# Own stage of a hybrid trunk kernel: token tiles in two buffers, squares taken a block later, parameter loads moved, drains left out

**Trace summary.** How to read it: one execution, slowest core, us unless ns; L and a number is a source line. 1 busy time by engine, 2 the same in 40 slices (tenths; PEclk the granted TensorE clock), 3 DMA queues, 4 the chain that set the end, 5 groups by cost and what they waited for, 6 DMA issues and landing times. The chain is left out here.

```text
span 1016.6 us, 12588 instructions; the slowest of 8 cores (986.6 to 1016.6 us)
## 1 busy us (share of the span) xinstructions
PE 892.8 (88%) x4506; PEld 736.1 (72%) x4506; DVE 526.5 (52%) x1192; ACT 417.9 (41%) x707; POOL 277.9 (27%) x274
## 2 busy tenths in 40 slices
PE   3789998469999999999999579889888889897998
PEld 3667787347888888888888448778677668686786
DVE  2569654283333444333343442856756865851691
ACT  3564644363334433333434332443343444352440
POOL 2201490310001100000110046475475484520000
PEclk9777887679999999999999855899899999899788
DMA  6945568363144232423422292424344453314931
GB/s 160 290 135 206 181 190 248 126 202 109 67 143 135 74 125 105 146 85 129 131 74 84 100 254 75 87 56 108 82 96 115 87 120 89 66 22 162 340 139 42
DMA packets 64581, 131.76 MB, mean 130 GB/s; under 512 B 5848, under 2 KB 36312, under 8 KB 61032
## 3 DMA queue, kind: packets, MB, share of 16 engines
q1 hardware_dynamic: 60568, 117.41, 38.3%
q0 software_dynamic: 3952, 13.55, 4.6%
HBM read 96.14 MB, written 34.80 MB: 129 GB/s over the span
## 5 line engine op out<-in xcount | busy, mean ns | idle before, releaser
L818 POOL TENSOR_TENSOR ke_x_rest<-key_xT,ke_x_lead 128x1024 fp32r<-128x1024 f32 x16 | 38.4, 2402 | 299.1 <-ACT ke_x_lead L919 299.1
L1597 ACT ACTIVATE at_probs<-at_st 128x512 f32<-128x512 f32 (+1 forms) x96 | 49.8, 526 | 161.7 <-PE at_st L1466 99.3
L1466 PE MATMUL at_st<-at_q,at_k 67*128 67x64 f32 (+7 forms) x512 | 105.6, 343 | 8.7 <-DVEq L1706 8.5
L113 PE MATMUL ow_blk<-ow_w_rest,ow_x_lead 128*128 128x512 f32 (+1 forms) x176 | 77.5, 440 | 33.0 <-DVE ow_w_rest L507 33.0
L1692 DVE TENSOR_REDUCE at_chunk_max<-at_s 128x1 f32<-128x512 f32 x96 | 64.9, 689 | 79.4 <-PE at_s L1436 53.1
L1483 PE MATMUL at_o<-at_probs,at_v 128*66 128x64 f32 (+3 forms) x512 | 97.2, 328 | 2.4 <-issue 2.4
L1466 PEld LDWEIGHTS at_st<-at_q,at_k 67*128 67x128 f32 (+1 forms) x512 | 84.6, 210 | 16.7 <-DVEq L1706 10.9
L507 DVE SCALAR_TENSOR_TENSOR ow_w_rest<-ow_w_raw,gain,ow_w_lead 128x512 fp32r<-128x512 f32 (+1 forms) x88 | 62.4, 768 | 40.9 <-ACT ow_w_lead L423 40.6
L1483 PEld LDWEIGHTS at_o<-at_probs,at_v 128*66 128x66 f32 x512 | 63.7, 154 | 18.9 <-issue 9.4
L114 PE MATMUL ow_blk<-ow_w_lead,ow_x_lead 128*128 128x512 f32 (+1 forms) x176 | 76.4, 434 | 0.0
L115 PE MATMUL ow_blk<-ow_w_lead,ow_x_rest 128*128 128x512 f32 (+1 forms) x176 | 75.9, 431 | 0.0
(11 more groups left out here) (377 smaller groups left out, 2152.0 us busy)
## 6 DMA issues: line engine op xcount, KB each, us to landing
ow_w_raw<-in_w_own SPq DMA_DIRECT2D x40, 512.0 KB, 5.8
me_w_raw<-in_w_mix SPq DMA_DIRECT2D x10, 1024.0 KB
key_xT<-in_xT SPq DMA_DIRECT2D x16, 512.0 KB, 4.9
ke_x_tok<-in_x SPq DMA_DIRECT2D x16, 512.0 KB
key_w<-in_w_key SPq DMA_DIRECT2D x24, 256.0 KB, 4.2
scratch_fv<-ke_fv_out SPq DMA_DIRECT2D x16, 264.0 KB, 3.3
scratch_mv<-ke_mv_out SPq DMA_DIRECT2D x16, 264.0 KB, 2.2
at_v<-scratch_fv SPq DMA_DIRECT2D x4, 1056.0 KB, 7.6
```

The source lines that it names most:

```text
L113: nc.tensor.matmul(out, v[0](k), w[1](k), start=first and k == 0, stop=False)
L818: pool.tensor_tensor(x_rest[:, t % 2, :, :], xT[:, t % 2, :, :], x_lead[:, t % 2, :, :].bitcast(F32), ALU.subtract).then_inc(x_split, 1)
L1466: ins = nc.tensor.matmul(out, k[0:f, ks].bitcast(F32), q[0:f, qs].bitcast(F32), start=True, stop=not diagonal)
L1597: nc.scalar.activation(probs[:, n % RING, 0:cols], st_ps[n % ST][:, 0:cols], ACT.Exp).then_inc(probs_ready, 1)
```

**Timings so far.**

| | us |
|---|---|
| time, median of 3 runs (lowest, highest) | 1011.63 (1008.27, 1013.02) |
| the profiled execution, its own time | 1018.34 |
| span in the profile, slowest core (fastest core) | 1016.6 (986.6) |
| TensorE matmul busy | 892.8 (88%) |
| VectorE busy | 526.5 (52%) |
| ScalarE busy | 417.9 (41%) |
| GpSimd busy | 277.9 (27%) |
| TensorE idle for `ow_w_rest`, whole own stage | 33.0 |
| TensorE idle at the start of the key stage, for `ke_w_rest` | 13.4 |

**Reference program.**

```python
h = rmsnorm(x, norm_g)          # x * rsqrt(mean(x*x) + eps) * g
proj = h @ w_in                 # 1024 -> 7080 columns
# cq, ckv, kpe, fq, fk, fv, ff, s5u, three gates, three merge gates
q = rmsnorm(cq, q_a_norm) @ w_q_up
...
dt = jnp.exp(log_dt)[:, None]   # parameters of the state-space layer
mag = jnp.exp(lr * dt)
a_re, a_im = mag * jnp.cos(li * dt), mag * jnp.sin(li * dt)
...
return x + merged @ w_out
```

**Modification.**

`TOK_AT` is 5: the two token tiles are fetched right behind the weights of piece 5 (before: piece 3), into two buffers. The two halves of the transposed x have a semaphore each, where ScalarE waited for both. Squares, mean, root and reciprocal (`norm_x`) stand behind the splits of block 1, where they stood ahead of them. The state-space parameters (seven transfers, about 1.1 MB, four of them 256 KB each) are issued when 8 pieces have been split, where they were issued at once. `KEY_FROM` is 12, it was 10. All four blocks are closed with `no_gpsimd_drain=True`.

```diff
--- before.py
+++ after.py
@@ -165,12 +165,12 @@
     PER = KD // RB
     NPC = PER * NBLK
     FIRST_GATE, FIRST_MIX = 2, 5
-    KEY_FROM = NPC - 2 * (KEY_AHEAD + 2) - 8
+    KEY_FROM, TOK_AT = 3 * PER, PER + 1
     with ExitStack() as ctx:
         m = Mem(nc, ctx, "ow")
         xT = m.sb("xT", [P, KD, OWN])
         x_lead, x_rest = (m.sb(f"x_{n}", [P, KD, OWN], F32R) for n in ("lead", "rest"))
-        x_tok = m.sb("x_tok", [P, D])
+        x_tok = m.sb("x_tok", [P, OT, D])
         square = m.sb("square", [P, D], BF16)
         stat = m.sb("stat", [P, 3, OT])
         gain = keep["gain"]
@@ -203,7 +203,8 @@
         t_ps = [m.ps(f"t{i}", [P, 4, P]) for i in range(2)]
         up_ps = [m.ps(f"up{i}", [P, CH]) for i in range(2)]
 
-        x_in, gain_in, tok_in, up_in, consts = m.sems("x_in", "gain_in", "tok_in", "up_in", "consts")
+        gain_in, up_in, consts = m.sems("gain_in", "up_in", "consts")
+        x_in, tok_in = ([m.sem(f"{n}_in{i}") for i in range(2)] for n in ("x", "tok"))
         w_in = [m.sem(f"w_in{i}") for i in range(RING)]
         squared, mean_ready, root_ready, rstd_ready = m.sems("squared", "mean_ready", "root_ready", "rstd_ready")
         x_leads, x_split, w_leads, w_split, up_leads, up_split = m.sems("x_leads", "x_split", "w_leads", "w_split",
@@ -235,7 +236,7 @@
             half, lo = divmod(part * RB, KD // 2)
             return (a["w_cq"][half] if blk == 0 else a["w_own"][2 * (blk - 1) + half])[:, lo:lo + RB, :]
 
-        with nc.Block() as block:
+        with nc.Block(no_gpsimd_drain=True) as block:
             @block.sync
             def _(sp):
                 sp.dma_start(gain[:, :], a["norm_g"]).then_inc(gain_in, 16)
@@ -244,12 +245,11 @@
                         sp.wait_ge(w_split, n - RING + 1)
                     if n < 2:
                         ks = slice(n * KD // 2, (n + 1) * KD // 2)
-                        sp.dma_start(xT[:, ks, :], a["xT_own"][:, ks, :]).then_inc(x_in, 16)
+                        sp.dma_start(xT[:, ks, :], a["xT_own"][:, ks, :]).then_inc(x_in[n], 16)
                     sp.dma_start(w_raw[:, n % RING, :, 0:widths[n // PER]], source(n)).then_inc(w_in[n % RING], 16)
-                    if n == RING - 1:
+                    if n == TOK_AT:
                         for t in range(OT):
-                            sp.wait_ge(squared, t)
-                            sp.dma_start(x_tok[:, :], a["x_own"][t]).then_inc(tok_in, 16)
+                            sp.dma_start(x_tok[:, t, :], a["x_own"][t]).then_inc(tok_in[t], 16)
                     if n == 2 * RING:
                         sp.dma_start(up_raw[:, :, :], a["w_q_up"]).then_inc(up_in, 16)
 
@@ -265,14 +265,15 @@
                 for dst, name in ((pos_i[:, :], "positions"), (inv[:, :], "inv_freq"), (gain_cq[:, :], "gain_cq"),
                                   (gain_f[:, :], "fox_q_norm"), (gain_m[:, :], "mla_q_norm")):
                     pool.dma_start(dst, a[name]).then_inc(small_in, 16)
-                for dst, name in ((lr[:, :], "s5_lr"), (li[:, :], "s5_li"), (dt[:, :], "s5_log_dt"), (b1[:, :, :], "s5_b_ri"),
-                                  (b2[:, :, :], "s5_b_ir"), (c1, "s5_c_ri"), (c2, "s5_c_ir")):
-                    pool.dma_start(dst, a[name]).then_inc(params_in, 16)
                 pool.memset(zeros[:, :], 0.0).then_inc(consts, 1)
                 pool.memset(ident[:, :], 0.0).then_inc(consts, 1)
                 pool.wait_ge(consts, 2)
                 pool.affine_select(out=ident[:, :], in_=ident[:, :], compare_op=ALU.not_equal, fill=1.0,
                                    base=0, pattern=[[-1, P]], channel_multiplier=1).then_inc(consts, 1)
+                pool.wait_ge(w_split, 2 * PER)
+                for dst, name in ((lr[:, :], "s5_lr"), (li[:, :], "s5_li"), (dt[:, :], "s5_log_dt"), (b1[:, :, :], "s5_b_ri"),
+                                  (b2[:, :, :], "s5_b_ir"), (c1, "s5_c_ri"), (c2, "s5_c_ir")):
+                    pool.dma_start(dst, a[name]).then_inc(params_in, 16)
                 st = Steps(pool, par_ready)
 
                 def powers():
@@ -303,7 +304,7 @@
                         st.then(pool.tensor_tensor(pi[:, :, STEP - d], W(2), W(4), ALU.add))
                     wide = lambda x: x.unsqueeze(2).to_broadcast([P, GROUPS, GC])
 
-                    ta, tb = (x_tok[:, t * GROUPS * GC:(t + 1) * GROUPS * GC].rearrange("p (g c) -> p g c", c=GC) for t in range(2))
+                    ta, tb = (x_tok[:, t, 0:GROUPS * GC].rearrange("p (g c) -> p g c", c=GC) for t in range(2))
                     for out_, x, y, op in ((bb1, b1, b2, ALU.add), (bb2, b2, b1, ALU.subtract)):
                         st.do(pool.tensor_tensor(ta, x[:, :, :], wide(W(8)), ALU.mult))
                         st.then(pool.tensor_tensor(tb, y[:, :, :], wide(W(10)), ALU.mult))
@@ -425,18 +426,19 @@
 
                 for n in range(PER):
                     if n < 2:
-                        act.wait_ge(x_in, 32)
+                        act.wait_ge(x_in[n], 16)
                         ks = slice(n * KD // 2, (n + 1) * KD // 2)
                         nc.scalar.activation(x_lead[:, ks, :], xT[:, ks, :], ACT.Copy).then_inc(x_leads, 1)
                     lead_of_w(n)
-                for t in range(OT):
-                    act.wait_ge(tok_in, 16 * t + 16)
-                    if t:
-                        act.wait_ge(squared, t)
-                    nc.scalar.activation(square[:, :], x_tok[:, :], ACT.Square, accum_out=stat[:, 0, t:t + 1]).then_inc(squared, 1)
-                act.wait_ge(mean_ready, 1)
-                nc.scalar.activation(stat[:, 2, :], stat[:, 1, :], ACT.Sqrt).then_inc(root_ready, 1)
-
+
+                def norm_x():
+                    for t in range(OT):
+                        act.wait_ge(tok_in[t], 16)
+                        if t:
+                            act.wait_ge(squared, t)
+                        nc.scalar.activation(square[:, :], x_tok[:, t, :], ACT.Square, accum_out=stat[:, 0, t:t + 1]).then_inc(squared, 1)
+                    act.wait_ge(mean_ready, 1)
+                    nc.scalar.activation(stat[:, 2, :], stat[:, 1, :], ACT.Sqrt).then_inc(root_ready, 1)
 
                 def root(s, n):
                     act.wait_ge(sums, n + 1)
@@ -469,6 +471,8 @@
                 for blk in range(NBLK):
                     for n in range(PER * (blk + 1), min(PER * (blk + 2), NPC)):
                         lead_of_w(n)
+                    if blk == 0:
+                        norm_x()
                     if blk == 3:
                         act.wait_ge(tables, 1)
                         flat = [x[:, :, :].rearrange("p t f -> p (t f)") for x in (sin_t, cos_t)]
@@ -519,15 +523,17 @@
                         tt(x_rest[:, ks, :], xT[:, ks, :], x_lead[:, ks, :].bitcast(F32), ALU.subtract).then_inc(x_split, 1)
                     rest_of_w(n)
 
-                dve.wait_ge(squared, OT)
-                ts(stat[:, 1, :], stat[:, 0, :], 1.0 / D, EPS, ALU.mult, ALU.add).then_inc(mean_ready, 1)
-                dve.wait_ge(root_ready, 1)
-                v.reciprocal(keep["rstd_own"][:, :], stat[:, 2, :]).then_inc(rstd_ready, 1)
-                dve.wait_ge(rstd_ready, 1)
-
-                dve.wait_ge(small_in, 80)
-                st.do(ts(gain_f[:, :], gain_f[:, :], HD ** -0.5, None, ALU.mult))
-                st.do(ts(gain_m[:, :], gain_m[:, :], MQ ** -0.5, None, ALU.mult))
+                def norm_x():
+
+                    dve.wait_ge(squared, OT)
+                    ts(stat[:, 1, :], stat[:, 0, :], 1.0 / D, EPS, ALU.mult, ALU.add).then_inc(mean_ready, 1)
+                    dve.wait_ge(root_ready, 1)
+                    v.reciprocal(keep["rstd_own"][:, :], stat[:, 2, :]).then_inc(rstd_ready, 1)
+                    dve.wait_ge(rstd_ready, 1)
+                    dve.wait_ge(small_in, 80)
+                    st.do(ts(gain_f[:, :], gain_f[:, :], HD ** -0.5, None, ALU.mult))
+                    st.do(ts(gain_m[:, :], gain_m[:, :], MQ ** -0.5, None, ALU.mult))
+
                 def rotary():
 
                     NA = NT + OT
```

**Estimate beforehand.** The prediction took TensorE to bound the kernel (892.8 of 1016.6 us busy). Gross 3 + 7 + 2 + 4 = 16 us, less 4 us returned, net 12 us: 1011.6 - 12 = 999.6, say 1000 us, 8 in 10 between 992 and 1008 us.

**Effect.** The kernel now needs 0.56% less time.

The changed kernel takes 1007.24 us (median of 19 runs) beside 1009.95 us before (19 runs). The ratio is 0.9944, 95% interval 0.9918 to 0.9971: 5.7 us faster (2.9 to 8.3). In the profiled execution the slowest core spans 1000.2 us (before 1016.6 us), but most of that is not the change's: the granted clock was higher (0.92 on this core, 0.886 before).

What follows compares the result with a forecast made beforehand.

Steps and rivals of the forecast that it cites:

- The start, 3 us: Head of the own stage: ScalarE starts only at 12.34 us; separate semaphores and parameters out of the way take 3 us off.
- The pause after block 0: Own stage, TensorE stands 8.49 us until 31.86 us; with squares hidden under block 1, 7 us of it go.
- the forecast's way to a slower kernel: Own stage held by transfers throughout: 2.1 MB, about 8 us, starve TensorE in the first blocks; about 1017 us, slower 0.06.
- 2 us for matmuls at the low clock after the pause: Own stage, after the pause that follows block 0: matmuls that ran at the low clock there give 2 us more.
- The drains, 1 us at each of four ends: Ends of stages: leaving out the drain gives an estimated 1 us at each of four ends, 4 us in all.
- 4 us taken back between 145 and 170 us: Own stage, 145 to 170 us: work coming earlier meets the same weights, stores and key weights, returning 4 us.
- the gross 12 us counted for the head: Head of the own stage: the start's 3 us, the pause's 7 us and the low clock's 2 us, before anything returns.

**Why the prediction was half right.**

The forecast was 1000 us, net 12 us down; measured were 5.7 us down (2.9 to 8.3). The direction was right and the size about twice too large. The median of 1007.24 us lies inside the range of 992 to 1008 us by less than 1 us, and that is luck as much as insight: one term of the sum was met, one was near in its total alone, and the largest was not met at all.

The main cause of what was measured: the kernel gained 2.7 us at the end of the own stage, where GpSimd's drain was left out (from the last store to the next stage's first work 6.4 us before, 3.7 us after), and about 2 us, with an error of 1 to 2 us, at its head. With the four drains left out alone the kernel took 0.9954 of the time before (0.9925 to 0.9983), that is, most of what the whole change brought (0.9944). With the token part alone it took 0.9963 (0.9922 to 1.0004), and with only the start changed (a semaphore for each half of x, parameters later) 1.0003 (0.9965 to 1.0041). These intervals overlap, so the whole times alone do not rank the parts; the 2.7 us rest on the rows of the stage's end, where the eight cores agree to 0.3 us. At equal clock (four cores of the changed kernel, beside the same stage code as before in an execution at that clock) it is 2.4 us ahead when block 2, the third column block, leaves PSUM (61.0 and 63.4 us) and 2.6 us ahead at the stage's last matmul (171.7 and 174.3 us; 173.8 us, so 2.1 us, if only the same four cores are taken). The cores of one execution spread over 4 to 9 us at these points, so this lead is known to 1 us at the first and to nearly 2 us at the second. Together 2.7 + 2.1 to 2.6 = 4.8 to 5.3 us. One edit of the change has no term in the forecast and no run of its own: the key stage's weights are fetched from piece 12 on and not from piece 10.

Term by term:

- *The start, 3 us, by a semaphore for each half of x and the parameters moved away.* The size was right: the first matmul comes at 10.6 us, and with the start as it was at 13.8 us in one execution and 14.9 us in another. What was missed is that it buys little by itself. With this part alone the lead was 3.0 us at the start, 1.0 us when block 2 left and 0.6 us at the end of the stage, and the last weight piece of block 2 was taken only 0.9 us earlier, the three before it 3.3 to 3.6 us. That the parameters, which now come at that place, delay it is argued from their place, not tested.
- *The pause after block 0, 7 of 8.49 us counted as gone, since the squares hide under block 1.* This is the step that failed. TensorE did start block 1 10.4 us earlier (19.3 us, and 29.7 us with the stage as it was), but it did not stand less. Where it had stood 7.8 us ahead of block 1 (mean of the cores; 5.4 to 8.5 us in the profile of before), it now stands 2.8 us inside block 1 and 4.9 us between blocks 1 and 2: 7.7 us. Two things hold it there, each shown by a run. Block 1 is held by transfers, as the forecast's way to a slower kernel had it for the whole stage: the tokens were put in the queue ahead of its third piece, and with their 1 MB left out that piece was taken at 22.3 instead of 25.9 us and TensorE stood 0.8 us inside the block instead of 2.8 us. Block 2 is held by a collision of two engines: VectorE splits its first piece, for which TensorE now waits, while GpSimd splits the weights of the up-projection, and one split of 741 ns took 3905 ns. With the parameter transfers and GpSimd's split, which stands behind them in its queue, issued 8 pieces later, TensorE stood 0.8 us ahead of block 2 instead of 4.9 us, started block 3 5.1 us earlier, and block 2 left PSUM 3.7 us earlier. Both changes have a share in the collision. Taking the pause ahead of block 1 away was enough for it: with the tokens alone moved and the parameters fetched at the start, VectorE's splits of block 2 lost 2.0 us (mean of the cores) and TensorE stood 3.2 us. Moving the parameters too tied GpSimd's split to the end of VectorE's splits of block 1, and the loss became 3.9 us, much the same on every core. The squares still cost something too, in front of block 2 instead of block 1: without them no core paused there, though seven paused one piece later, where the slow split then fell, and block 2 left 2.8 us earlier. These amounts overlap and are not to be added.
- *2 us for matmuls at the low clock after the pause.* They were not saved. The low clock moved with the pause. On the slowest core before, from 31.9 to 36.9 us, and on that of the changed kernel, from 36 to 42 us (length, busy us by engine, clock, DMA share, GB/s):

```profile
31.90:36.90 5.00, 5.00 (x12) 3.94 (x13) 3.88 (x6) 3.47 (x7) 0.00 (x0) 0.50 0.75 243
36.00:42.00 6.00, 3.62 (x9) 2.85 (x10) 6.00 (x7) 2.20 (x4) 1.77 (x1) 0.50 0.71 249
```

  The granted clock was 0.50 of full speed in both, the lower of its two levels. Between 20 and 60 us it was so for 7.2 us before and 8.1 us after (means of 8 cores), and for 3.9 us where the parameters and GpSimd's split came later and the pause ahead of block 2 was 0.8 us.
- *The drains, 1 us at each of four ends.* The 1 us was set without a row to take it from. The sum was near (about 3 us for 4), the distribution wrong: 2.7 us at the first end, 0.5 us at the second, nothing at the third, and at the last 0.4 us more instead of less. Only at the own stage's end is GpSimd the engine that works last, issuing stores up to 1.6 us after the last matmul. At the key stage's last matmul it had been idle for 49.9 us, at that of the attention for 27.8 us, and a drain that is done long before the others arrive costs nothing. That idleness is the reason is read from the trace and was not tested by a run of its own.
- *4 us taken back between 145 and 170 us, where the transfers are 0.90 busy.* It did not happen there. From the leaving of block 2 to that of block 10 the kernels at the high clock need 109.7 to 111.4 us with a lead of 0 to 6 us alike. What was taken back was taken back before 61 us, and it was more: of the gross 12 us counted for the head (3 + 7 + 2) 2.1 to 2.6 us arrived.

The Trainium skill's page "SBUF — State Buffer", section "Who interferes with whom", states that a VectorE instruction with two SBUF inputs contends with a GpSimd instruction that reads SBUF, and that the port pair they share is an exclusive lock. The trace agrees: the slow split reads raw and leading weights from SBUF, GpSimd's subtraction of two SBUF tiles ran from 35.48 to 39.22 us, and the split that started at 35.86 us ended only at 39.77 us, 0.55 us after it.

One more reading needs care. The profiled execution of the kernel before ended its own stage at 179.0 us, the same stage's code in another execution at 174.3 us, mostly because the granted clock from 105 to 140 us was 0.78 to 0.81 in the one and 0.95 to 1.00 in the other. Whoever compares the two profiles of before and after alone sees a head gain of 5.2 us at that point, where the comparison at equal clock shows 2.1 to 2.6 us.

**What to carry to other kernels.**

When a wait is removed, add up the idle time of the waiting engine before and after, over the next few blocks: here a pause of 7.8 us went and two of 7.7 us came. Ask for each engine what it will do at the time of the work that was pulled forward, and look at the engines whose queue was only reordered. GpSimd's 5 us split had met VectorE's splits in the kernel before too, and TensorE did not pause; once TensorE waited for exactly the piece that it met, delaying GpSimd's split was worth 4.1 us of TensorE's idle time. Bytes asked for ahead of the weights in the same queue delay the weights by their own transfer time: 1 MB, 3.6 us. A drain at a stage's end cost 2.7 us where its engine was the last to finish and at most 0.5 us where it was not, so read which engine that is before giving each end the same price.

**What the runs showed of the hardware.**

- A VectorE split of 128x512 (741 ns) took 3905 ns while GpSimd subtracted two SBUF tiles of 128x1536 (3.73 us). In the kernel before the same two met as well, on every core in the second piece of block 2 (longest split 1.7 to 3.9 us on the eight cores), and it cost TensorE no pause on any of them: TensorE had started block 1 some 10 us later than in the changed kernel and was still at work on what had been split for it.
- The same instructions of the own stage, from 105 to 140 us, were granted 0.78 to 0.81 of full speed on all cores in one execution, 0.95 to 1.00 in another, and four cores of each kind in a third. From the leaving of block 2 to the stage's last matmul the first needed 114.8 us and the second 110.9 us; the two differed by 1.1 us at the first matmul already, before either had a lowered clock.
- At the high clock TensorE meets a pause near 142 us that the profile of the kernel before has on no core: 3.3 to 8.5 us on all cores with the drains alone left out, and on the four high-clock cores of the changed kernel, as on its slowest core:

```profile
137.97 1.15 POOL L337 DMA_DIRECT2D scratch_mix<-ow_out  x2 [0.30 <-POOL ow_par L311]
...
141.25 0.69 ACT L467 ACTIVATE ow_out<-ow_blk,rstd_own 128x512 f32<-128x512 f32 x1 [11.65 <-PE ow_blk L115]
...
145.24 0.80 PE L113 MATMUL ow_blk<-ow_w_rest,ow_x_lead 128*128 128x512 f32 x1 [4.11 <-DVE ow_w_rest L511]
```

GpSimd works on the parameters from about 107 to 138 us and issues the stores of two finished blocks only then. ScalarE, which needs those output buffers, stands 11.65 us, and the weights behind it in its queue come late. That the pause comes from GpSimd's order of work is read from these rows; no run took it away.
